# A hybrid attention and pooling layer on eight cores: earlier weight loads, two z blocks finished one tile later, the norm row on another queue, the last output tile in two halves

## The chip, the cores and the metric

The kernel runs on the 8 cores of one Trainium2 chip. Every core does the same work on its own 1,024 positions of the input and nothing is exchanged between cores. The metric is the device time of the slowest core, in microseconds (us).

## What is computed

The reference is one decoder layer on x of shape (2, 4096, 2048). Cut to what matters:

```python
h = rms_norm(x, norm_gain)
proj = einsum('bsd,de->bse', h, w_in)               # 16384 columns
q, k, v, z_attn, u_pool, z_pool, gates = split(proj)
# three dilated sliding window attentions of q, k, v, mixed by softmax denominators
y_attn = (attn * silu(z_attn)) @ w_branch_attn
# per group g: causal mean of u_pool over 2, 4, 8 or 16 positions, minus u_pool, times pool_maps[g]
y_pool = (pool * pool_scale * silu(z_pool)) @ w_branch_pool
merged = sigmoid(g_attn) * y_attn + sigmoid(g_pool) * y_pool
x = x + merged @ w_out
```

## The kernel before, in words

Each core takes 1,024 own positions and 2,048 positions ahead of them (the halo, needed by the dilated windows). Activations live in SBUF transposed, model dimension on partitions: `hTo` holds the own positions (with 16 of the halo ahead of them), `hTh` the halo.

**First stage, the part that the change touches.** x comes in tiles of 128 rows by 2,048 float32 (1 MB each): nine own tiles j = 0 to 8 (the ninth has 16 own rows and 112 halo rows), then 15 halo tiles. SP issues the x tiles (`issue_x`, L511) into four buffers during the own tiles. Tile j + 4 is issued when `x_scale` of tile j has freed its buffer. POOL issues the weight blocks (`load_w`, L484; 1 MB of float32 in DRAM, cast to bf16 on the way, four buffers `wr`), behind the small identity matrix `ident`. ScalarE's queue carries one small table of constants.

For every own tile, ScalarE squares and sums it (`x_square`, L538: one pass of 2,048 elements and two single-column steps), VectorE scales it into bf16 (`x_scale`, L552), TensorE transposes it in two halves into two PSUM banks (`x_turn`, L564), and VectorE copies the halves into `hTo` (`own_evict`, L576). The norm gain reaches all partitions through eight float32 matmuls of a one-row tile `grow` that SP loads first (L495).

The loop over own tiles (L751) writes the order of each engine's instructions out by hand. In pass j it issues: `x_square(j + 2)`, both halves of `x_turn(j)`, `x_scale(j + 1)`, both `own_evict(j)`, then the projections of tile j - 1 on two pooling blocks (`u_group`, L641: 16 matmuls of 128 columns each and one ScalarE copy). Every engine runs its own instructions in this order, so one that waits holds up all that follow it on that engine. Passes 5 and 6 end with `z_early` (L693): a projection of 512 columns on a z block, then on ScalarE the three steps of `silu` (Exp, Ln, Exp, L671), then one VectorE product, which also frees the PSUM bank. The projections share three PSUM banks `pp` in turn. By their count the z block of pass 6 takes the bank that the z block of pass 5 had.

The weights of the two pooling blocks are asked for ahead of the loop (L529), those of the two z blocks in passes 1 and 2 (L761). Each request names an x tile that must have landed before POOL issues it (`behind`), which keeps the order of the transfers.

After the own tiles, the order of work is set by a planner in the program (`Sched.op`, L58, and `pump`, L277): it keeps an estimated clock for every engine and each issuing queue and places the tasks of the halo tiles, of the pooling maps and of the attention between matmuls when their inputs are due by these estimates. TensorE then works through pooling, q, k, v, attention, gates and the merge.

**Last stage.** The output projection (L1226) runs over 4 column groups and 8 row tiles: 16 matmuls of 512 columns into one of four banks, one VectorE step that halves the sum and adds x, and one store of 256 KB by SP. When the last store has landed the program ends.

Names that the rows use: `s_jk` is the dumped output of `x_square` for own tiles, `s_stat` its statistics, `s_xn` the output of `x_scale`, `p_pnd` the banks of the transposes, `s_ua` the target of the `u_group` copy, `s_rr` the intermediate of `silu`, `s_zs` the finished z block, `s_pm` the pooling maps, whose load POOL issues as soon as x tile 8 has landed.

Of the kernel before, what the change touches and what calls it, by code (L numbers as in the profile page):

```python
# [8 lines left out]
ALU = mybir.AluOpType  # L9

D = 2048
KC = 16
# [7 lines left out]
PRE = 16  # L20

CQ, CK, CV, CZA, CU, CZP, CG = 0, 3072, 6144, 9216, 10240, 11264, 12288
# [282 lines left out]
def build_program(debug=False):  # L305
# [6 lines left out]
    gain = nc.dram_tensor("gain", [1, D], F32, kind="ExternalInput").ap()  # L312
# [4 lines left out]
    out_d = nc.dram_tensor("out", [TOWN, D], F32, kind="ExternalOutput").ap()  # L317
# [4 lines left out]
    with es:  # L322
# [5 lines left out]
        def place(name, shape, dt, at=None):  # L328
            n = 1
            for s in shape[1:]:  # L330
                n *= s
            nbytes = n * (4 if dt == F32 else 2)
            if at is None:
                at = pos[0]
                pos[0] += ((nbytes + 31) // 32) * 32
                assert pos[0] <= limit, (name, pos[0], limit)
            assert at + nbytes <= limit, (name, at, nbytes, limit)
            span[name] = (at, at + nbytes)
            return nc.alloc_sbuf_tensor_at("s_" + name, shape, dt, offset=at)
# [43 lines left out]
        grow = place("gr", [1, D], F32, at=aT_at)  # L383
# [26 lines left out]
        mT = zC.put("mT", [128, KC, TOWN], BF16)  # L410
        wo = [None] * 4
# [8 lines left out]
        xr_t = [zT.put(f"xr{i}", [128, 512], F32) for i in range(4)]  # L420
        ob_t = [zT.put(f"ob{i}", [128, 512], F32) for i in range(4)]
# [16 lines left out]
        S = Sched(nc, sems)  # L438
# [24 lines left out]
        def mm(out, lhsT, rhs, start, stop, n, reads, writes):  # L463
            S.op("pe", lambda t: t.matmul(out, lhsT=lhsT, rhs=rhs, start=start, stop=stop),  # L464
                 reads=reads, writes=writes, cost=n / 2400.0 + 0.0025)
# [12 lines left out]
        def stt(out, in0, scalar, in1, op0, op1, n, reads, writes, cost=None):  # L478
            S.op("dve", lambda v: v.scalar_tensor_tensor(out=out, in0=in0, scalar=scalar, in1=in1, op0=op0, op1=op1),  # L479
                 reads=reads, writes=writes, cost=cost if cost is not None else 0.16 + n * 0.00105)  # L480
# [10 lines left out]
        def load_wblock(col0, behind=()):  # L491
            return load_w(w_in, col0, behind)

        B_gr, B_of = Buf("gr"), Buf("of")
        S.op("sp", lambda s: s.dma_start(out=grow[:], in_=gain), writes=[B_gr], dsem="dc1", kb=8)  # L495
        S.op("dve", lambda v: v.memset(onef[:], 1.0), writes=[B_of])
        S.op("pool", lambda g: g.dma_start(out=ident[:], in_=idn_d), writes=[B_id], dsem="dc0", kb=64)
        B_gb = Buf("gb")
# [27 lines left out]
        x_op = {}  # L526
        for j in range(4):
            issue_x(j)
        w01 = [load_wblock(CU, [x_op[0]]), load_wblock(CU + 128, [x_op[1]])]  # L529

        XLATE = 5.0
        tile_task = {}
# [40 lines left out]
        def vcopy(o_ap, i_ap, n, reads, writes):  # L573
            S.op("dve", lambda v: v.tensor_copy(out=o_ap, in_=i_ap), reads=reads, writes=writes, cost=0.1 + n * 0.00058)  # L574

        def own_evict(j, half, pi):  # L576
            ks = slice(half * 8, half * 8 + 8)
            i_ap = tp_t[pi].rearrange("p (k c) -> p k c", c=128)
            if j < 8:
                vcopy(hTo[:, ks, j * 128:j * 128 + 128], i_ap, 1024, [pnd.B[pi]], [B_hO[j]])  # L580
            else:
                vcopy(hTo[:, ks, TOWN:TOWN + PRE], i_ap[:, :, 0:16], 128, [pnd.B[pi]], [B_hO[8]])
                vcopy(hTh[:, ks, THALO - 128:THALO - 16], i_ap[:, :, 16:128], 896, [pnd.B[pi]], [B_hH[15]])
            pnd.free(pi)
# [45 lines left out]
        def proj_own(wi, lo, n):  # L630
            return project(wi, lambda kc: hTo[:, kc, lo:lo + n], n, own_reads(lo, lo + n))
# [59 lines left out]
        B_zs = [Buf("zs0"), Buf("zs1")]  # L691

        def z_early(eb2, wi, m):  # L693
            i = proj_own(wi, PRE + 512 * m, 512)
            TK.acquire(rr)
            ri = rr.take("main")
            silu(i, ri)
            tt(zs_t[eb2][:, 512 * m:512 * m + 512], pp_t[i][:], rr_t[ri][:], ALU.mult, 512, [pp.B[i], rr.B[ri]],
               [B_zs[eb2]])
            rr.free(ri)  # L700
            pp.free(i)
# [38 lines left out]
        for q in range(4):  # L740
            i = pp.take("gain")
# [9 lines left out]
        for j in range(9):  # L751
            if j < 7:
                x_square(j + 2, bx[j + 2])
            turned = [x_turn(j, 0), x_turn(j, 1)]
            xn.free(slot[j])
            if j < 8:
                x_scale(j + 1, bx[j + 1])
            own_evict(j, 0, turned[0])
            own_evict(j, 1, turned[1])
            if j == 1 or j == 2:  # L760
                w01.append(load_wblock(CZP + (j - 1) * 128, [x_op[j + 2]]))  # L761
            if j:
                for blk in range(2):
                    u_group(blk, w01[blk], 128 * j - 128, 144 if j == 8 else 128)
            if j == 5 or j == 6:
                z_early(j - 5, w01[2 + j - 5], 0)
        acopy(hTh[:, :, THALO - PRE:THALO], hTo[:, :, 0:PRE], 256, [B_hO[0]], [B_hH[15]])
        S.op("pool", lambda g: g.dma_start(out=pm[:], in_=pmaps.rearrange("p (g e) -> p g e", g=8)),
             writes=[B_pm], dsem="dc3", kb=1024, behind=[x_op[8]])
# [383 lines left out]
        B_mT = [Buf(f"mT{i}") for i in range(KC)]  # L1153
        B_wo = [Buf(f"wo{i}") for i in range(4)]
        xr = Ring(xr_t, "xr")
        ob = Ring(ob_t, "ob")
        for b in [B_pT, B_wo[1]] + tga.B + tgp.B:
            inherit(b, B_hH)
        S.op("sp", lambda s: s.dma_start(out=pT[:], in_=pt_d.rearrange("p (e t) -> p e t", e=8)),
             reads=[B_ptd], writes=[B_pT], dsem="dp1", kb=2048)  # L1160
        S.op("dve", lambda v: v.tensor_scalar_mul(out=halfb[:], in0=cst[:, C_BG:C_BG + 32], scalar1=0.5),
             reads=[B_cst], writes=[B_halfb])
# [61 lines left out]
        banks = [(pp_t[i], pp.B[i]) for i in range(3)] + [(pS, B_pS)]  # L1224
        n_out = 0
        for cg in range(4):  # L1226
            cs = slice(512 * cg, 512 * cg + 512)
            for tt_ in range(8):
                ts_ = slice(128 * tt_, 128 * tt_ + 128)
                xi = xr.take("main")  # L1230
                xr.free(xi)
                S.op("act", lambda a, xi=xi, tt_=tt_, cs=cs: a.dma_start(
                    out=xr_t[xi][:], in_=xh[THALO + 128 * tt_:THALO + 128 * tt_ + 128, cs]),
                    writes=[xr.B[xi]], dsem=f"dr{xi}", kb=256)
                P, BP = banks[n_out % 4]
                n_out += 1
                for db in range(KC):
                    mm(P[:], mT[:, db, ts_], wo[cg][:, db, :], db == 0, db == KC - 1, 512, [B_mT[db], B_wo[cg]], [BP])
                oi = ob.take("main")
                ob.free(oi)  # L1240
                stt(ob_t[oi][:], P[:], 0.5, xr_t[xi][:], ALU.mult, ALU.add, 512, [BP, xr.B[xi]], [ob.B[oi]])
                S.op("sp", lambda s, oi=oi, ts_=ts_, cs=cs: s.dma_start(out=out_d[ts_, cs], in_=ob_t[oi][:]),
                     reads=[ob.B[oi]], dsem=f"do{oi}", kb=256)
        S.emit()
    return nc

# [87 lines left out]
```

How the kernel before makes its waits and increments, by code:

```python
        def run(ename, eng):  # L144
            w = waited[ename]
            for o in streams[ename]:
                for k, d in o.deps.items():
                    if d.eng == "pe" and ename == "pe" and not d.isdma:
                        continue
                    if w[k] < d.semval:
                        eng.wait_ge(sems[k], d.semval)
                        w[k] = d.semval
                ins = o.fn(eng)
                if o.signal:
                    ins.then_inc(sems[o.key], 16 if o.isdma else 1)
            for k, v in final.items():
                if w[k] < v:
                    eng.wait_ge(sems[k], v)
                    w[k] = v
```

## Time and profile before

| | |
|---|---|
| median of 3 runs | 1601.21 us (1600.38 to 1602.24) |
| the profiled execution's own time | 1585.82 us |
| its span on the slowest core, core 6 | 1584.3 us |
| spans of the eight cores, 0 to 7 | 1580.2, 1575.4, 1581.7, 1573.4, 1582.4, 1574.8, 1584.3, 1582.4 us |
| TensorE busy | 1549.4 us, 98% of the span |
| VectorE, ScalarE, GpSimd busy | 640.2, 602.4, 86.9 us |

Read it so: the span runs from the first to the last instruction of core 6. The profiled execution lies 1.5 us above its span and 15.4 us below the median of the three runs. TensorE is the engine with the least idle time, 34.9 us in the whole span; it was at half clock in some stretches of the first 120 us.

### The profile page before, as it was taken

To read this page: it belongs to the slowest core of one execution; us is meant where nothing else is said; L and a number is where in the kernel's file an instruction comes from. 1 tells how busy PE (TensorE), PEld (TensorE's weight loads), DVE (VectorE), ACT (ScalarE), POOL (GpSimd) and SP (SyncE) were. 2 spreads that over 40 slices of the span, in tenths; PEclk is the share of its full clock that TensorE was granted. 3 is DMA by queue.
4 is the path that set the end of the run, shared out by engine and by line. 5 is a ranking of instruction groups with operands and counts; after the bars stand their busy time and mean duration, and the time that the engine had idled before them with its cause. 6 is when DMAs were issued, how large, how long until landed. Compare 5 with 4: busy or idle time off the path is not lost.

```text
span 1584.3 us, 27008 instructions; the slowest of 8 cores (1573.4 to 1584.3 us)
## 1 busy us (share of the span) xinstructions
PE 1549.4 (98%) x10200; PEld 934.9 (59%) x10200; DVE 640.2 (40%) x839; ACT 602.4 (38%) x985; POOL 86.9 (5%) x168
## 2 busy tenths in 40 slices
PE   6899999999999999999999999999999999999998
PEld 4555668746874846848656864856544444444443
DVE  5677723165514445543165515454522111113221
ACT  4566535353434543455353435553641111110000
POOL 0000000000000000000000000000000101000000
PEclk9989999999999999999999999999999999999999
DMA  9798441123131143241123131143544565542893
GB/s 244 185 237 209 97 90 32 28 51 73 33 54 34 35 75 71 38 78 32 28 52 73 32 54 34 35 86 61 123 77 85 105 106 98 89 80 40 189 224 120
DMA packets 42929, 138.04 MB, mean 87 GB/s; under 512 B 7025, under 2 KB 8049, under 8 KB 39537
## 3 DMA queue, kind: packets, MB, share of 16 engines
q0 software_dynamic: 23552, 85.58, 32.1%
q1 hardware_dynamic: 14498, 42.29, 8.4%
q10 hardware_dynamic: 4752, 8.44, 1.9%
q8 instruction: 83, 1.36, 0.3%
q14 instruction: 44, 0.36, 0.1%
HBM read 206.86 MB, written 10.49 MB: 137 GB/s over the span
## 4 chain that ended last, share of the span: by engine, by line
PE 93%; DMA 3%; DVE 2%; ACT 1%; issue 1%; SPq 0%; DVEq 0%; ACTq 0%; POOLq 0%
PE p_pp L464 77%; PE p_pnd L464 6%; PE p_psc L464 5%; PE p_pS L464 4%; DMA s_xt<-xh 1%; DMA pt_spill<-s_pt 1%; DMA s_wr<-w_in 1%; PE p_pnd L568 1%; DVE s_ub L475 1%; ACT s_xn L545 0%; ACT s_rr L468 0%; DVE s_xn L479 0%; DVE s_hTo L574 0%; DVE s_aT L479 0%; ACT s_hTh L472 0%
## 5 line engine op out<-in xcount | busy, mean ns | idle before, releaser
L464 PE MATMUL p_pp<-s_hTo,s_wr 128*128 128x512 bf16 (+4 forms) x3616 | 769.7, 367 | 9.5 <-DMA s_wr<-w_in 5.3
L464 PEld LDWEIGHTS p_pp<-s_hTo,s_wr 128*128 128x128 bf16 x3616 | 343.6, 99 | 370.9 <-issue 26.6
L479 DVE SCALAR_TENSOR_TENSOR s_kS<-p_pp,s_cst,s_rr 128x512 bf16<-128x512 f32 (+1 forms) x96 | 94.7, 986 | 273.4 <-ACT s_rr L468 267.4
L464 PE MATMUL p_pp<-s_wr,s_hTo 128*128 128x256 bf16 x1536 | 175.4, 273 | 0.0
L464 PEld LDWEIGHTS p_pp<-s_wr,s_hTo 128*128 128x128 bf16 x1536 | 160.7, 118 | 6.4
L464 PE MATMUL p_pp<-s_wr,s_hTh 128*128 128x256 bf16 x1344 | 159.5, 273 | 0.0
L464 PE MATMUL p_pp<-s_hTh,s_wr 128*128 128x512 bf16 (+1 forms) x768 | 155.7, 353 | 0.0
L468 ACT ACTIVATE s_rr<-p_pS 128x512 f32<-128x512 f32 x144 | 83.6, 580 | 181.5 <-PE p_pS L464 174.1
L464 PEld LDWEIGHTS p_pp<-s_wr,s_hTh 128*128 128x128 bf16 x1344 | 145.3, 136 | 1.9
L468 ACT ACTIVATE s_rr<-s_rr 128x512 f32<-128x512 f32 x208 | 128.5, 618 | 19.1 <-ACT s_rr L468 0.4
L487 POOL DMA_DIRECT2D s_wr<-w_in x128 | 67.6, 529 | 1219.2 <-PE p_pp L464 764.0
L464 PEld LDWEIGHTS p_pp<-s_hTh,s_wr 128*128 128x128 bf16 x768 | 70.6, 98 | 75.9 <-issue 2.3
L479 DVE SCALAR_TENSOR_TENSOR s_tga<-s_tga,p_psc 128x512 f32<-128x512 f32 x32 | 22.0, 687 | 204.0 <-PE p_psc L464 204.0
L468 ACT ACTIVATE s_sq<-p_pp 128x512 bf16<-128x512 f32 x144 | 83.0, 576 | 54.9 <-PE p_pp L464 54.7
L468 ACT ACTIVATE s_tga<-p_pp,s_halfb 128x512 f32<-128x512 f32 x32 | 22.0, 687 | 166.7 <-PE p_pp L464 166.7
L464 PE MATMUL p_pp<-s_wo,s_mT 128*128 128x512 bf16 x384 | 84.2, 379 | 0.0
L468 ACT ACTIVATE s_E<-p_psc 128x512 bf16<-128x512 f32 x96 | 57.5, 599 | 59.5 <-PE p_psc L464 58.8
L479 DVE SCALAR_TENSOR_TENSOR s_qS<-p_pp,s_cst,s_rr 128x512 bf16<-128x512 f32 x48 | 48.5, 1010 | 61.4 <-ACT s_rr L468 60.9
L475 DVE TENSOR_TENSOR s_E<-s_E,s_mskb 128x512 bf16<-128x512 bf16 x96 | 40.8, 425 | 76.9 <-ACT s_E L468 76.7
L472 ACT CAST s_vSc<-p_pp 128x512 bf16<-128x512 f32 (+1 forms) x58 | 33.8, 582 | 97.0 <-PE p_pp L464 97.0
L479 DVE SCALAR_TENSOR_TENSOR s_xn<-s_xt,s_stat,s_gb 128x2048 bf16<-128x2048 f32 x24 | 56.3, 2350 | 25.8 <-ACT s_stat L468 24.5
L464 PEld LDWEIGHTS p_pp<-s_wo,s_mT 128*128 128x128 bf16 x384 | 37.6, 98 | 45.3
(75 smaller groups left out, 1205.0 us busy)
## 6 DMA issues: line engine op xcount, KB each, us to landing
s_wr<-w_in POOLq DMA_DIRECT2D x128, 512.0 KB, 5.5
s_xt<-xh SPq DMA_DIRECT2D x23, 1024.0 KB, 10.8
s_wr<-w_y POOLq DMA_DIRECT2D x16, 512.0 KB, 5.5
s_wo<-w_out POOLq DMA_DIRECT2D x16, 512.0 KB, 8.6
s_xr<-xh ACTq DMA_DIRECT2D x32, 256.0 KB, 7.8
out<-s_ob SPq DMA_DIRECT2D x32, 256.0 KB, 6.5
pt_spill<-s_pt SPq DMA_DIRECT2D x8, 256.0 KB, 6.6
s_pT<-pt_spill SPq DMA_DIRECT2D x1, 2048.0 KB, 12.9
```

What stands on the lines that cost most here:

```text
L464: S.op("pe", lambda t: t.matmul(out, lhsT=lhsT, rhs=rhs, start=start, stop=stop), reads=reads, writes=writes, cost=n / 2400.0 + 0.0025)
L468: S.op("act", lambda a: a.activation(out=out, in_=in_, func=func, **kw), reads=reads, writes=writes, cost=0.18 + n * 0.00085)
L472: S.op("act", lambda a: a.copy(out=out, in_=in_), reads=reads, writes=writes, cost=0.17 + n * 0.00083)
L475: S.op("dve", lambda v: v.tensor_tensor(out=out, in0=in0, in1=in1, op=op), reads=reads, writes=writes, cost=cost if cost is not None else ...
L479: S.op("dve", lambda v: v.scalar_tensor_tensor(out=out, in0=in0, scalar=scalar, in1=in1, op0=op0, op1=op1), reads=reads, writes=writes, co ...
L487: S.op("pool", lambda g: g.dma_start(out=wr[:, i], in_=src[row0:row0 + 128, :].rearrange("p (k c) -> p k c", k=KC)), behind=behind, writes ...
L568: S.op("pe", lambda t, kc=kc, k8=k8: t.transpose(tp_t[pi][:, k8 * 128:(k8 + 1) * 128], xn_t[ni][:, kc * 128:(kc + 1) * 128], ident[:]), re ...
```

## The change

Five edits. The one-row norm gain is loaded by ScalarE's queue and not by SP's. The first pooling weight block waits for no x tile, the second for tile 0 and not tile 1, and the two z weight blocks for tiles 2 and 3 and not for tiles 3 and 4. `z_early` is cut in two: the projection stays at the end of passes 5 and 6, while the `silu` steps and the product (`z_fin`) come in passes 6 and 7, between `own_evict` and the projections. The last of the 32 output tiles is computed in two halves of 256 columns, each in a bank of its order, with a step and a store of its own; the second store uses a semaphore of its own.

```diff
@@ -492,7 +492,7 @@
             return load_w(w_in, col0, behind)
 
         B_gr, B_of = Buf("gr"), Buf("of")
-        S.op("sp", lambda s: s.dma_start(out=grow[:], in_=gain), writes=[B_gr], dsem="dc1", kb=8)
+        S.op("act", lambda a: a.dma_start(out=grow[:], in_=gain), writes=[B_gr], dsem="dc1", kb=8)
         S.op("dve", lambda v: v.memset(onef[:], 1.0), writes=[B_of])
         S.op("pool", lambda g: g.dma_start(out=ident[:], in_=idn_d), writes=[B_id], dsem="dc0", kb=64)
         B_gb = Buf("gb")
@@ -526,7 +526,7 @@
         x_op = {}
         for j in range(4):
             issue_x(j)
-        w01 = [load_wblock(CU, [x_op[0]]), load_wblock(CU + 128, [x_op[1]])]
+        w01 = [load_wblock(CU), load_wblock(CU + 128, [x_op[0]])]
 
         XLATE = 5.0
         tile_task = {}
@@ -691,7 +691,9 @@
         B_zs = [Buf("zs0"), Buf("zs1")]
 
         def z_early(eb2, wi, m):
-            i = proj_own(wi, PRE + 512 * m, 512)
+            z_fin(eb2, m, proj_own(wi, PRE + 512 * m, 512))
+
+        def z_fin(eb2, m, i):
             TK.acquire(rr)
             ri = rr.take("main")
             silu(i, ri)
@@ -757,13 +759,15 @@
                 x_scale(j + 1, bx[j + 1])
             own_evict(j, 0, turned[0])
             own_evict(j, 1, turned[1])
+            if j == 6 or j == 7:
+                z_fin(j - 6, 0, zb)
             if j == 1 or j == 2:
-                w01.append(load_wblock(CZP + (j - 1) * 128, [x_op[j + 2]]))
+                w01.append(load_wblock(CZP + (j - 1) * 128, [x_op[j + 1]]))
             if j:
                 for blk in range(2):
                     u_group(blk, w01[blk], 128 * j - 128, 144 if j == 8 else 128)
             if j == 5 or j == 6:
-                z_early(j - 5, w01[2 + j - 5], 0)
+                zb = proj_own(w01[2 + j - 5], PRE, 512)
         acopy(hTh[:, :, THALO - PRE:THALO], hTo[:, :, 0:PRE], 256, [B_hO[0]], [B_hH[15]])
         S.op("pool", lambda g: g.dma_start(out=pm[:], in_=pmaps.rearrange("p (g e) -> p g e", g=8)),
              writes=[B_pm], dsem="dc3", kb=1024, behind=[x_op[8]])
@@ -1234,13 +1238,21 @@
                     writes=[xr.B[xi]], dsem=f"dr{xi}", kb=256)
                 P, BP = banks[n_out % 4]
                 n_out += 1
-                for db in range(KC):
-                    mm(P[:], mT[:, db, ts_], wo[cg][:, db, :], db == 0, db == KC - 1, 512, [B_mT[db], B_wo[cg]], [BP])
                 oi = ob.take("main")
                 ob.free(oi)
-                stt(ob_t[oi][:], P[:], 0.5, xr_t[xi][:], ALU.mult, ALU.add, 512, [BP, xr.B[xi]], [ob.B[oi]])
-                S.op("sp", lambda s, oi=oi, ts_=ts_, cs=cs: s.dma_start(out=out_d[ts_, cs], in_=ob_t[oi][:]),
-                     reads=[ob.B[oi]], dsem=f"do{oi}", kb=256)
+                parts = [(0, 512)] if (cg, tt_) != (3, 7) else [(0, 256), (256, 256)]
+                for part, (c0, cn) in enumerate(parts):
+                    if part:
+                        P, BP = banks[n_out % 4]
+                    for db in range(KC):
+                        mm(P[:, c0:c0 + cn], mT[:, db, ts_], wo[cg][:, db, c0:c0 + cn], db == 0, db == KC - 1, cn,
+                           [B_mT[db], B_wo[cg]], [BP])
+                    o_ap = ob_t[oi][:, c0:c0 + cn]
+                    stt(o_ap, P[:, c0:c0 + cn], 0.5, xr_t[xi][:, c0:c0 + cn], ALU.mult, ALU.add, cn, [BP, xr.B[xi]],
+                        [ob.B[oi]])
+                    cs = slice(512 * cg + c0, 512 * cg + c0 + cn)
+                    S.op("sp", lambda s, o_ap=o_ap, ts_=ts_, cs=cs: s.dma_start(out=out_d[ts_, cs], in_=o_ap),
+                         reads=[ob.B[oi]], dsem="dp2" if part else f"do{oi}", kb=cn // 2)
         S.emit()
     return nc
```

## Rows read from the trace of the kernel before

**Rows 1.** Engine busy time in two stretches: span, then PE, PEld, DVE, ACT, POOL; clock, DMA share, GB/s.

```profile
0.00:62.00 62.00, 40.27 (x401) 30.19 (x402) 36.02 (x35) 29.21 (x58) 3.50 (x10) 0.94 0.88 231
200.00:1420.00 1220.00, 1220.00 (x8162) 751.33 (x8161) 463.41 (x645) 485.65 (x781) 68.09 (x129) 1.00 0.34 62
```

**Rows 2.** Timeline, first 30 us: start us, us, engine, line, operation [idle before, releaser].

```profile
1.07 0.35 SPq L495 DMA_DIRECT2D s_gr<-gain  x1
1.48 28.28 SPq L522 DMA_DIRECT2D s_xt<-xh  x8
1.55 0.66 POOL L497 DMA_DIRECT2D s_ident<-idn  x1 [0.86 <-POOLq L306]
...
8.99 0.53 POOL L487 DMA_DIRECT2D s_wr<-w_in  x1 [6.78 <-DMA s_xt<-xh]
...
20.71 1.64 PE L464 MATMUL p_pp<-s_hTo,s_wr 128*128 128x128 bf16 x16 [0.27 <-DMA s_wr<-w_in]
27.39 1.87 PE L464 MATMUL p_pp<-s_hTo,s_wr 128*128 128x128 bf16 x16 [5.03 <-DMA s_wr<-w_in]
```

**Rows 3.** DMA issues of 0 to 2 us: KB, us to landing.

```profile
s_ident<-idn POOLq DMA_DIRECT2D x1, 32.0 KB, 10.7
```

**Rows 4.** DMA queues: packets, MB written, share; first 9 to 13.3 us, then 13.3 to 24.

```profile
q0 software_dynamic: 65, 0.01, 3.1%
...
q0 software_dynamic: 236, 0.90, 50.1%
q1 hardware_dynamic: 243, 1.73, 49.8%
```

**Rows 5.** Timeline of ScalarE and POOL, 45 to 53 us.

```profile
45.75 1.91 ACT L545 ACTIVATE s_jk<-s_xt 128x2048 bf16<-128x2048 f32 x1 [2.75 <-DMA s_xt<-xh]
...
48.55 0.61 ACT L468 ACTIVATE s_rr<-p_pp 128x512 f32<-128x512 f32 x1
...
50.21 0.53 POOL L768 DMA_DIRECT2D s_pm<-pmaps  x1 [20.60 <-DMA s_xt<-xh]
50.51 1.89 ACT L545 ACTIVATE s_jk<-s_xt 128x2048 bf16<-128x2048 f32 x1
```

**Rows 6.** Timeline of VectorE, 50 to 61 us.

```profile
50.71 0.69 DVE L475 TENSOR_TENSOR s_zs<-p_pp,s_rr 128x512 f32<-128x512 f32 x1 [4.17 <-ACT s_rr L468]
51.32 2.34 DVE L479 SCALAR_TENSOR_TENSOR s_xn<-s_xt,s_stat,s_gb 128x2048 bf16<-128x2048 f32 x1
...
58.11 2.34 DVE L479 SCALAR_TENSOR_TENSOR s_xn<-s_xt,s_stat,s_gb 128x2048 bf16<-128x2048 f32 x1
```

**Rows 7.** Timeline of TensorE, 51 to 66 us.

```profile
51.65 3.61 PE L464 MATMUL p_pp<-s_hTo,s_wr 128*128 128x512 bf16 x16 [1.06 <-DVE s_zs L475]
55.10 1.06 PE L568 MATMUL p_pnd<-s_ident,s_xn 128*128 128x128 bf16 x16
56.00 1.95 PE L464 MATMUL p_pp<-s_hTo,s_wr 128*128 128x128 bf16 x32
61.20 0.61 PE L568 MATMUL p_pnd<-s_ident,s_xn 128*128 128x128 bf16 x8 [3.26 <-DVE s_hTo L574]
...
63.34 2.92 PE L464 MATMUL p_pp<-s_hTo,s_wr 128*128 128x144 bf16 x23 [0.74 <-DVE s_hTo L574]
```

**Rows 8.** Two stretches of 2 us; the third number from the right is the granted clock.

```profile
32.00:34.00 2.00, 2.00 (x37) 2.00 (x35) 1.80 (x1) 0.87 (x4) 0.00 (x0) 0.95 1.09 252
66.00:68.00 2.00, 2.00 (x18) 1.36 (x16) 1.82 (x2) 0.92 (x3) 1.55 (x3) 0.91 0.05 8
```

**Rows 9.** Timeline of TensorE, the first halo wait.

```profile
111.62 1.01 PE L568 MATMUL p_pnd<-s_ident,s_xn 128*128 128x128 bf16 x8 [3.59 <-DVE s_xn L479]
```

**Rows 10.** The tail: VectorE's last step, stores of 1570 to 1585 us, and a run of 256-column matmuls.

```profile
1577.55 0.69 DVE L479 SCALAR_TENSOR_TENSOR s_ob<-p_pS,s_xr 128x512 f32<-128x512 f32 x1 [2.76 <-PE p_pS L464]
...
out<-s_ob SPq DMA_DIRECT2D x3, 256.0 KB, 2.5
...
202.54 3.66 PE L464 MATMUL p_pp<-s_wr,s_hTo 128*128 128x256 bf16 x32
206.03 1.91 PE L464 MATMUL p_pp<-s_wr,s_hTh 128*128 128x256 bf16 x16
```

## The prediction

> **What bounds the kernel now.** I read the stretches first, because a whole-span average hides the stages. From 200 to 1420 us TensorE is busy all the time, and there no edit of this change does anything. In the first 62 us it is busy 40.27 us [rows 1]: here, and in the few microseconds behind the last matmul, is all that the change can reach.
>
> Then the timeline of that stretch. The first weight block is hardly late (0.27 us), the second is late by 5.03 us [rows 2]. But a stall counts only if it reaches the end of the stage. The DMA engines have a share of 0.88 over the whole 62 us [rows 1], and x tile 7 is squared the moment it lands (45.75 us, behind a wait of 2.75 us for it) while tile 8 has landed by 50.21 us, when the load that waits for it is issued [rows 5]. So up to 50 us the stage runs at the pace of the transfers: nine x tiles and four weight blocks of 1 MB each have to come in before it, in whatever order. What follows 50 us is a chain of engines. TensorE waits 1.06 us for the z product, 3.26 us and 0.74 us for VectorE's copies [rows 7], and those copies are late since VectorE held `x_scale` of tiles 7 and 8 behind the two z products (50.71 then 51.32 us) [rows 6]. The last group of own matmuls starts at 63.34 us [rows 7], and I take that start, corrected for the clock, as the end of the stage.
>
> **The norm row on ScalarE's queue.** SP's first x transfer starts at 1.48 us because the row was issued ahead of it at 1.07 us [rows 2]. It now starts 0.41 us sooner, and as the stage waits for transfers up to tile 8 I take the whole 0.4 us off its landing. The bound on the other side is 0: if the engines share HBM with seven other cores the start may not matter. ScalarE has nothing to do until x tile 0 lands, so its two issues are covered, and the row itself is issued at the same time as before. If ScalarE's issue were slower, the eight gain matmuls would hide it: they are done long before the first transpose needs TensorE.
>
> **The weights one tile sooner.** POOL's queue is served in order. The identity, 32 KB, issued at 1.55 us [rows 2], took 10.7 us to land [rows 3]; between 9 and 13.3 us that queue moved 65 packets with 0.01 MB, so only the identity's [rows 4]. The first block, issued at 8.99 us [rows 2], was behind it and could not have gained more than about 2 us from an earlier request. Between 13.3 and 24 us the two queues moved 50.1% and 49.8% [rows 4]: while a weight block is on its way the x tiles get half. So the second block lands about 2 us sooner (5.03 us of wait becomes about 3), x tiles 2 to 6 land up to 1.5 us later, and tiles 7 and 8, behind which all four blocks lay already, land where they did. Value on the path: 0. Its bounds: 2 us gained (the whole shift of the blocks) and 1.5 us lost (that of the tiles). I take 0 because the sum of bytes ahead of tile 8 is the same. All three stalls before 50 us then change places without reaching the end.
>
> **The z blocks finished a pass later.** This moves four instructions per block: three on ScalarE, one on VectorE. On ScalarE, the steps of the first z block ran from 48.55 us, in the gap before `x_square` of tile 8, and cost that square only 0.3 us (50.51 against 50.21) [rows 5]. After the change they are queued behind that square, because pass 6 issues `x_square(8)` first. Worked out: tile 8 has landed at 50.2; from the start of a square to the first silu step it is 2.80 us [rows 5], less 0.3 us because the two `u_group` copies that lay between now come after the silu, so 2.5, which gives 52.7. From the first silu step to the product it is 50.71 - 48.55 = 2.16 us, 54.86 [rows 5, 6]. From the product to the second z block's matmuls 51.65 - 50.71 = 0.94 us, since they take the same PSUM bank: 55.8 [rows 6, 7]. Less 0.4 us for the earlier tile: 55.4, against 51.65 before. That is what the move costs: TensorE waits for the bank 4.8 us where it waited 1.06, and behind that wait in its queue stand the transposes of tile 7, the projections of tile 6 and all of tile 8.
>
> What it gains: `x_scale` of tile 7 no longer waits for the first product (2.8 us sooner, but its transposes stand behind the z matmuls), and `x_scale` of tile 8, at 55.6 and not 58.11 us, is finished before TensorE can use it. From the z matmuls on: 3.45 us to the transposes, 0.90 to the projections, 1.81 for these, which start at once, [rows 7] and then the transposes of tile 8 follow without the wait of 3.26 us. For them, their copies and the release I take 2.0 us: it was 63.34 - 61.20 = 2.14 with the copies of tile 7 in between [rows 7]. The last group then starts at 55.4 + 3.45 + 0.90 + 1.81 + 2.0 = 63.56 us, against 63.34: a tie, 0.2 us lost.
>
> **The clock.** After the wait of 5.03 us, 16 matmuls of 128 columns took 1.87 us where 32 take 1.95 later: 1.2 GHz and not 2.4 [rows 2, 7]. Full clock was back by about 32.2 us (a mean of 0.95 from 32 us) [rows 8], 4.8 us after work began again. In the stage's end, half clock lasted until 66.36 us (0.91 over 66 to 68) [rows 8], so the last group lost (66.36 - 63.34) / 2 = 1.5 us. The wait for the bank, now about 4.8 us, is like that first wait: I expect the second z block to run at half clock for 4.8 us and lose 2.4 us, and full clock at the last group, since no long wait is left before it. Net 0.9 us lost. If the clock holds instead, 1.5 us is gained. Stage: 0.2 + 0.9 = 1.1 us lost.
>
> **After the stage.** All work shifts together. The planner's clocks move alike for engines and queues, so I expect the same order of halo tiles, and the wait of 3.59 us at 111.62 [rows 9] remains. Cost 0; its bounds are that wait removed, with the half clock behind it (another 2.8 us by the same reasoning as above), or the same added.
>
> **The last tile in halves.** Sixteen more matmuls but as many columns: 32 of 256 columns take 206.03 - 202.54 = 3.49 us against 3.45 for 16 of 512 [rows 7, 10], 0.04 lost. VectorE's last step is 0.69 us for 512 columns [rows 10]; for half I take 0.42, 0.27 us gained. The last store, 2.5 us for 256 KB [rows 10], has half the bytes; no row shows how much of it is fixed, so its half saves between 0 and 1.25 us. At the 231 GB/s of the early stretch [rows 1] the bytes take 1.1 of the 2.5 us, so I take half of that, 0.5. Together 0.7 us gained, 0.2 to 1.5 by the bounds. The Trainium skill, "DMA: Bandwidth & Descriptors", section "Anatomy of one DMA — SWDGE (gpsimd) path", gives a fixed 2.0 us and the bytes at 436 GB/s. By it 128 KB less would save an estimated 0.3 us and not 0.5, and the tail would gain 0.5 us. It is a fit for the software queue, this store is on the hardware one, and no row here shows a half-sized store.
>
> **Sum.** 1.1 lost, 0.7 gained: 0.4 us slower in the profiled execution, 1585.82 to 1586.2. That execution is 15.4 us below the median of the three runs; I carry the difference over to it: 1601.2 + 0.4 = 1601.6 us. A measurement of this kernel can tell about 0.2%, 3.2 us, from no change.
>
> **The rivals.**
> - *The clock holds or the z block loses less* (0.18). Against it stands the wait of 5.03 us, for it that the wait of 3.26 us in the stage's end cost less than half of that, 1.5 us. Then 1.5 - 0.2 = 1.3 us are gained in the stage and 0.7 in the tail: 1599.2 us.
> - *Faster through the halo* (0.22). `x_scale` of tile 8 frees its buffer 2.5 us sooner, so the next halo tile is asked for sooner and at a time when the DMA engines are idle. If that carries down to 111.62 us, the 3.59 us wait and 2.8 us of half clock go [rows 9]: 1601.6 - 6.4 = 1595.2 us. Against it: the later tiles are issued when their buffers come free, not one by one with this.
> - *Slower through the transfers* (0.14). With weights on the way without a break, x tiles get half from 13 us on [rows 4]. If the mix also costs throughput and tile 8 lands later by one transfer's worth, (50.21 - 1.48) / 13 = 3.7 us [rows 2, 5], the whole chain of passes 6 to 8 hangs on it one for one: 1605.3 us. It decides from 2.8 us (1604.4 us). For it: TensorE's order now has nothing between tile 8's landing and the z block. Against: the same bytes.
> - *It does nothing* (0.08): the silu steps find a gap ahead of tile 8's square after all and only the tail is gained, 1600.5 us.
> - *The forecast* (0.38), by itself 1600 to 1604.6 us by the bounds of the gain row, the clock and the tail.
>
> Faster by over 0.2% is below 1598.0: the halo case and 0.02 of the clock's, 0.24. Slower is above 1604.4: the transfers and 0.04 of the forecast's edge, 0.18. The rest, 0.58, is within. The range takes in the centres of both outer cases: 1595 to 1606.
>
> **What would show it.** `x_square` of tile 8 before the first silu step on ScalarE; the silu at about 52.5 us; the second z block at about 55.4 us, behind a wait of near 5 us for the product, and at half clock; no 3.26 us wait before tile 8's transposes; the last group at about 66 us with full clock. The second weight block's wait at 3 us and not 5.03. The wrong points would be a z block before 54 us, a tile 8 that lands before 49 or after 52 us, or a wait at 111 us that is gone.

## The result, and the profile after

| | before | after |
|---|---|---|
| median, runs of this comparison | 1600.83 us (1600.38 to 1602.24) | 1584.56 us (1584.47 to 1585.16) |
| ratio, with its 95% interval | | 0.9898 [0.988, 0.9916] |
| profiled execution: its time, span | 1585.82, 1584.3 us | 1585.16, 1583.4 us |

The change makes the kernel 16 us faster: the forecast of 1601.6 us was wrong, and so was its range. (Executions in which one die ran over 1% slower than the other are left out of the ratios, which compare means, and those of 1630 us and more also out of the medians and counts; the executions left are called undisturbed.) Yet the two profiled executions differ by 0.7 us only. So the gain is not in the difference of these two traces. It is in what separates the profiled execution of before from its own median, and for that the kernel before had to be profiled once more. First the spans and mean clocks by core of that second profile of before (its time 1599.85 us):

```profile
core 3: 1579.9 us, clock 0.995
core 4: 1598.3 us, clock 0.977
core 5: 1597.2 us, clock 0.977
core 6: 1582.3 us, clock 0.994
```

The same view of after:

```profile
core 4: 1583.4 us, clock 0.992
```

Six cores of before are where all cores of after are. Cores 4 and 5 are 15 us or more longer than any of these, at a lower clock. The stretches of before's core 4, in the second profile (us; span, busy time and count of PE, PEld, DVE, ACT, POOL; clock, DMA share, GB/s), show where:

```profile
58.00:60.00 2.00, 0.34 (x7) 0.17 (x4) 2.00 (x2) 0.27 (x1) 0.00 (x0) 1.00 0.00 0
60.00:62.00 2.00, 0.40 (x5) 0.43 (x6) 1.90 (x3) 0.00 (x0) 0.00 (x0) 0.82 0.00 0
62.00:64.00 2.00, 1.47 (x14) 1.18 (x12) 1.36 (x5) 0.00 (x0) 0.00 (x0) 0.50 0.53 147
70.00:72.00 2.00, 2.00 (x11) 0.94 (x10) 1.90 (x2) 1.82 (x5) 0.00 (x0) 1.00 1.09 180
74.00:76.00 2.00, 2.00 (x11) 0.87 (x9) 2.00 (x2) 1.82 (x4) 0.00 (x0) 0.81 1.10 111
80.00:100.00 20.00, 20.00 (x133) 12.49 (x132) 14.94 (x15) 12.35 (x22) 1.05 (x2) 0.81 0.90 226
74.00:234.00 160.00, 160.00 (x980) 96.91 (x978) 95.24 (x96) 82.09 (x135) 8.48 (x16) 0.81 0.66 152
240.00:300.00 60.00, 60.00 (x485) 46.37 (x484) 23.31 (x35) 31.26 (x47) 1.76 (x4) 1.00 0.23 42
```

and the same stretches of its core 3:

```profile
80.00:100.00 20.00, 20.00 (x154) 12.82 (x152) 15.70 (x16) 13.47 (x23) 1.05 (x2) 1.00 0.95 211
74.00:234.00 160.00, 153.93 (x1069) 96.62 (x1067) 103.52 (x107) 90.99 (x151) 9.54 (x18) 0.99 0.71 162
```

Read it from the top. TensorE idles in the 3.26 us wait before tile 8's transposes [rows 7], the clock falls to half (1.2 GHz), comes back to full (2.4 GHz) by 70 us, and at about 73 us falls to a level between the two, 0.81, for 160 us. TensorE is busy all the while (160.00 of 160), so every matmul is paid in full: 133 are done between 80 and 100 us where core 3 does 154. The bill is 160 x 0.19 = 30 us of clock. Core 3 idles 6.1 us in the same stretch, in waits that a slower TensorE doesn't have, and loses about 2 us to half clock, so about 22 us are left to explain a difference in span of 18.4; the cores differ by some us among themselves in any case.

After (core 4, its slowest) has no such stretch. These rows answer to [rows 1, 8]:

```profile
0.00:62.00 62.00, 42.19 (x383) 32.30 (x384) 35.26 (x33) 28.55 (x56) 3.52 (x10) 0.89 0.90 237
200.00:1420.00 1220.00, 1218.11 (x8156) 749.65 (x8154) 463.22 (x645) 485.56 (x781) 68.07 (x129) 1.00 0.35 62
40.00:50.00 10.00, 7.13 (x77) 6.17 (x76) 7.51 (x7) 6.71 (x18) 0.00 (x0) 0.76 1.01 275
58.00:80.00 22.00, 20.55 (x191) 13.60 (x190) 16.86 (x23) 12.60 (x24) 2.65 (x5) 1.00 0.65 126
```

TensorE's timeline of after, which answers to [rows 7, 9]:

```profile
56.42 3.61 PE L464 MATMUL p_pp<-s_hTo,s_wr 128*128 128x512 bf16 x16 [1.08 <-DVE s_zs L475]
62.55 1.06 PE L568 MATMUL p_pnd<-s_ident,s_xn 128*128 128x128 bf16 x16
64.41 11.51 PE L464 MATMUL p_pp<-s_hTo,s_wr 128*128 128x144 bf16 x80 [0.80 <-DVE s_hTo L574]
111.37 1.01 PE L568 MATMUL p_pnd<-s_ident,s_xn 128*128 128x128 bf16 x8 [4.03 <-DVE s_xn L479]
```

The 3.26 us wait is gone, the last group starts where it did, and the clock is full from 58 to 80 us. ScalarE and VectorE in the same stretch [rows 5, 6]:

```profile
50.86 1.91 ACT L545 ACTIVATE s_jk<-s_xt 128x2048 bf16<-128x2048 f32 x1 [0.95 <-DMA s_xt<-xh]
53.36 0.58 ACT L468 ACTIVATE s_rr<-p_pp 128x512 f32<-128x512 f32 x1
55.48 0.69 DVE L475 TENSOR_TENSOR s_zs<-p_pp,s_rr 128x512 f32<-128x512 f32 x1 [0.78 <-ACT s_rr L468]
56.09 2.34 DVE L479 SCALAR_TENSOR_TENSOR s_xn<-s_xt,s_stat,s_gb 128x2048 bf16<-128x2048 f32 x1
```

The first 30 us of after [rows 2]:

```profile
1.06 23.00 SPq L522 DMA_DIRECT2D s_xt<-xh  x7
2.20 0.55 POOL L487 DMA_DIRECT2D s_wr<-w_in  x1
19.52 1.75 PE L464 MATMUL p_pp<-s_hTo,s_wr 128*128 128x128 bf16 x16
25.66 1.86 PE L464 MATMUL p_pp<-s_hTo,s_wr 128*128 128x128 bf16 x16 [4.39 <-DMA s_wr<-w_in]
```

And the tail [rows 10]: VectorE's last two steps.

```profile
1573.48 0.42 DVE L479 SCALAR_TENSOR_TENSOR s_ob<-p_pS,s_xr 128x256 f32<-128x256 f32 x1 [1.05 <-PE p_pS L464]
1575.94 0.42 DVE L479 SCALAR_TENSOR_TENSOR s_ob<-p_pp,s_xr 128x256 f32<-128x256 f32 x1 [2.03 <-DMA out<-s_ob]
```

The last step waits 2.03 us for the store of the first half: both halves stand in one output buffer, which the program counts as one. The forecast had not seen this wait. What it costs is read from the start of the last tile's matmuls to the end of the span. In the first profile of before and in after these matmuls start so:

```profile
1573.62 3.62 PE L464 MATMUL p_pS<-s_wo,s_mT 128*128 128x512 bf16 x16
```

```profile
1571.26 1.91 PE L464 MATMUL p_pS<-s_wo,s_mT 128*128 128x256 bf16 x16
```

From there to the end it is 10.7 us in before and 12.1 in after (10.6 and 12.1 in the mean of the cores): the halves lose 1.5 us.

### The profile page after: what moved, and what is told of

The parts are those of the page before. It is cut to its first block, busy times and chain, and to the rows that moved or that the text cites. A ratio compares the mean times of both kernels' runs of the same rounds, so it can differ in the third digit from the quotient of the medians.

```text
span 1583.4 us, 27047 instructions; the slowest of 8 cores (1577.0 to 1583.4 us)
## 1 busy us (share of the span) xinstructions
PE 1545.1 (98%) x10216; PEld 935.8 (59%) x10216; DVE 639.8 (40%) x840; ACT 602.3 (38%) x985; POOL 86.9 (5%) x168
## 4 chain that ended last, share of the span: by engine, by line
PE 90%; DMA 4%; DVE 2%; ACT 2%; issue 1%; SPq 0%; DVEq 0%; ACTq 0%
PE p_pp L464 74%; PE p_pnd L464 6%; PE p_psc L464 5%; PE p_pS L464 3%; DMA s_xt<-xh 3%; DMA pt_spill<-s_pt 1%; DVE s_ub L475 1%; ACT s_xn L545 1%; PE p_pnd L568 1%; ACT s_rr L468 1%; DVE s_xn L479 0%; DMA s_rot<-s_qS 0%; DMA s_rot<-s_kS 0%; ACT s_jk L545 0%; DVE s_kS L475 0%
## 5 line engine op out<-in xcount | busy, mean ns | idle before, releaser
L464 PE MATMUL p_pp<-s_wo,s_mT 128*128 128x512 bf16 (+1 forms) x400 | 86.1, 375 | 0.0
```

## The experiments

They ran in four sets, each on one chip with runs of the kernel before among them: the first on chip 2, the second on chip 14, the third on chip 1, the fourth on chip 1 again, 20 minutes later. The theory that came out of the first set is **theory C**: the 3.26 us wait in front of tile 8's transposes lets the clock fall to half, it comes back inside work that leaves TensorE no idle time, and out of that pairs of cores go to 0.81. Its rivals are told where an expectation names them. In the sums below an execution counts as having the 0.81 stretch if both cores of a pair (0 and 1, 2 and 3, 4 and 5, 6 and 7) have a mean clock below 0.982.

**before_again**: no edit.

> The kernel before, unchanged, timed as if it were a change. Theory A (the 16 us of the result come from the program): it is within 0.2% of the kernel before, all its executions lie at 1600 to 1602 us, and its spans are those of the first profile, about 1584 us, with the rest outside the span. Theory B (most of the 16 us is a property of some executions, not of the program): among its executions there are some near 1585 us and some near 1601 us, or all shift together with those of the kernel before, and the spans of the long ones show where the 16 us lie, on which cores and at which clock.

1600.86 us against 1600.64; ratio 0.9999 [0.9967, 1.0031]. Of the 11 undisturbed executions 10 have one to three pairs with the stretch and take 1599.9 to 1601.9; the eleventh has none and takes 1582.34. So the first profile of before was of the rare kind, without the long stretch, and most of the 15.4 us is this stretch.

**after_again**: the change, no edit.

> The changed kernel once more. Theory A: ratio 0.990, 1585 us against 1601 us, in every round. Theory B: the ratio is between 0.997 and 1.003 once both kernels are run in the same rounds, and the spans of both are alike.

1585.15 us (1583.46 to 1585.96), ratio 0.9894 [0.9879, 0.9908]; none of 5 executions has the stretch.

**z_only**: only the later finish of the two z blocks.

```diff
         def z_early(eb2, wi, m):
-            i = proj_own(wi, PRE + 512 * m, 512)
+            z_fin(eb2, m, proj_own(wi, PRE + 512 * m, 512))
...
+            if j == 6 or j == 7:
+                z_fin(j - 6, 0, zb)
...
-                z_early(j - 5, w01[2 + j - 5], 0)
+                zb = proj_own(w01[2 + j - 5], PRE, 512)
```

> Only the z blocks are finished a pass later. By my prediction's chain: the second z block starts at 55.8 us, the wait before the transposes of tile 8 is gone, the last own group starts at 64 us, 0 to 1.5 us slower in the span. Theory A asks one of the edits to carry some 16 us outside the span: if it is this one, the time is 1585 us; if not, 1601 us. Theory B: within 2 us of the kernel before.

1584.58 us, ratio 0.9892 [0.9878, 0.9906]: the whole gain is this edit's. Its slowest core, 3, on TensorE and then by stretches:

```profile
55.70 6.19 PE L464 MATMUL p_pp<-s_hTo,s_wr 128*128 128x512 bf16 x16 [4.76 <-DVE s_zs L475]
66.27 4.10 PE L464 MATMUL p_pp<-s_hTo,s_wr 128*128 128x144 bf16 x41 [0.80 <-DVE s_hTo L574]
```

```profile
58.00:60.00 2.00, 2.00 (x6) 0.68 (x5) 0.00 (x0) 0.00 (x0) 0.00 (x0) 0.50 0.57 102
62.00:64.00 2.00, 2.00 (x40) 2.00 (x37) 1.38 (x2) 1.82 (x4) 0.00 (x0) 1.00 0.00 0
80.00:100.00 20.00, 20.00 (x148) 12.61 (x147) 15.08 (x15) 12.90 (x22) 1.06 (x2) 1.00 0.99 215
```

The wait for the bank and the half clock behind it are as forecast (4.8 us; 2.4 us lost, here 6.19 - 3.61 = 2.6). But the clock comes back at 61 us, ahead of the transposes and projections of tiles 6 to 8, and stays.

**tail_only**: only the last tile in halves, as the change has it.

> Only the last output tile in two halves. The profile of the changed kernel shows VectorE's last step behind a wait of 2.03 us for the first half's store, since both halves lie in one buffer. Expected in the span: nothing gained, 0 to 1 us lost. Theory A: if this edit carries the 16 us (the last store and the end of the program lie here), 1585 us; theory B: 1600 to 1602 us where the kernel before has that too.

1601.76 us, ratio 0.9998 [0.9962, 1.0034]; 9 of 10 executions with the stretch. It touches nothing before 1500 us, and the stretch is there. From the start of the last tile's matmuls to the end it is 11.5 us in the mean of the cores, 0.9 more than in before.

**warm_before**: the kernel before with 16 useless matmuls where the wait was.

```diff
+            if j == 8:
+                for _ in range(16):
+                    mm(psc_t[0][:], wr[:, w01[0], 0, :], hTo[:, 0, PRE:PRE + 512], True, True, 512,
+                       [B_wr[w01[0]]] + own_reads(PRE, PRE + 512), [psc.B[0]])
```

> The kernel before with 16 matmuls of 512 columns more, of no use, into an idle bank ahead of the transposes of tile 8, where TensorE waits 3.26 us. They keep TensorE busy through the wait and change nothing else in its order. Theory C (what costs the 16 us is the drop to half clock before the last own group and the return to full clock inside the dense stretch behind it, after which a pair of cores is granted 0.81 for some 160 us): no drop at 61 us, no stretch of 0.81, 1582 to 1586 us. Rival D (the order of the z steps on ScalarE and VectorE, or the load of the vector engines beside the matmuls, calls the 0.81): 1600 us and a pair at 1598 us as before.

1581.91 us (1581.14 to 1582.84), ratio 0.9886 [0.9872, 0.9899]. Its TensorE, core 6:

```profile
59.49 3.40 PE L464 MATMUL p_psc<-s_hTo,s_wr 128*128 128x512 bf16 x15
62.73 0.61 PE L568 MATMUL p_pnd<-s_ident,s_xn 128*128 128x128 bf16 x8
64.75 5.61 PE L464 MATMUL p_pp<-s_hTo,s_wr 128*128 128x144 bf16 x47 [0.65 <-DVE s_hTo L574]
```

Nothing starts sooner; the idle time is only filled, the clock is 1.00 from 54 to 82 us on all cores, and 18 us go. What is left is the time of the kernel before in the executions that have no stretch (1581.7 to 1582.3 us, four of them). This is the run that settles the place. It doesn't tell the idle time from the half clock behind it: the matmuls take away both.

**cold_z**: z_only, with two useless VectorE products in front of tile 8's copies, so that a wait comes back: not the one before tile 8's transposes, but one before the last own group, right behind them.

```diff
+            if j == 8:
+                for n in (2048, 1024):
+                    S.op("dve", lambda v, n=n: v.tensor_tensor(out=junk[:, 0:n], in0=gb[:, 0:n], in1=gb[:, 0:n],
+                                                               op=ALU.mult), reads=[B_gb], writes=[B_jk], cost=0.0)
```

> The z blocks finished a pass later, and two VectorE products of 2048 and 1024 elements more, of no use, between the second z product and the copies of tile 8: some 3.5 us, in which TensorE has nothing to do. That puts a wait of about 4 us back ahead of the last own group. Theory C: the clock falls at about 65 us and is back at about 70 us, in the dense stretch; a pair of cores at 0.81 for some 160 us in most executions, about 1600 us (0 to 3 us more for the work itself). Rival D: 3.5 us for the work and 1.5 for the half clock, 1588 to 1590 us, and no stretch of 0.81.

Median 1604.77 us, ratio 1.0006 [0.9974, 1.0038]. Six of eight undisturbed executions have the stretch and take 1603.8 to 1606.4, two have not and take 1588.3 and 1589.0. The gain of z_only is gone: the two products cost about 4 us by themselves (1588.3 and 1589.0 against 1584.6 of z_only, on another chip) and bring back 17. The profiled execution is one of the two without the stretch, so its trace shows the wait and the half clock only (core 3):

```profile
70.08 6.24 PE L464 MATMUL p_pp<-s_hTo,s_wr 128*128 128x144 bf16 x39 [3.94 <-DVE s_hTo L574]
```

```profile
72.00:74.00 2.00, 2.00 (x19) 2.00 (x17) 1.24 (x1) 0.28 (x1) 1.05 (x2) 0.50 0.03 8
```

**tail_fixed**: the change, with the second half of the last tile in the next output buffer (`ob.take` inside the loop over the halves).

> The changed kernel, with the second half of the last tile in the next output buffer and not in the first half's. Expected: VectorE's last step follows the last matmuls by 0.3 us and no longer waits 2.03 us for the first store; from the last matmul to the end of the span about 1 us less than in the changed kernel; total 1584 us against 1585, which the timing may not tell apart. Rival: the store of the second half ends the span at the same time whichever buffer it comes from, 0 us.

1583.24 us (1581.7 to 1584.37), ratio 0.9893 [0.9879, 0.9906]. VectorE's last step now waits for its matmuls:

```profile
1575.06 0.42 DVE L479 SCALAR_TENSOR_TENSOR s_ob<-p_pp,s_xr 128x256 f32<-128x256 f32 x1 [1.25 <-PE p_pp L464]
```

That step waits 2.03 - 1.25 = 0.8 us less. From the start of the last tile's matmuls to the end it is 10.6 us in the mean of the cores, against 12.1 in after and 10.6 with the whole tile in before: the 1.5 us are back, and nothing more. The medians, on different chips, differ by 1.9.

**silu_first**: tail_fixed, with the first z block's `silu` ahead of `x_square(8)`, and its product right behind `x_scale(7)`.

```diff
+            if j == 6 or j == 7:
+                TK.acquire(rr)
+                zr = rr.take("main")
+                silu(zb, zr)
...
+            if j == 6:
+                z_mul(0, 0, zb, zr)
```

> As tail_fixed, and the three silu steps of the first z block ahead of the square of tile 8 on ScalarE (their place before the change), with the product behind the scaling of tile 7 and ahead of the copies of tile 6 on VectorE. My chain then gives the second z block at 51.7 us and the last own group at about 60 us against 64.4 in the changed kernel, with no wait long enough for the clock: 3 to 4 us less, 1580 to 1582 us. Rival: the halo tiles wait longer instead (the wait near 111 us grows by what is gained), 1584 us. If the 0.81 comes back with the z block at its old time (rival D), 1600 us.

1580.34 us (1580.1 to 1582.02), ratio 0.9879 [0.9864, 0.9894], 2.9 us below tail_fixed on the same chip (2.3 by the means). Core 7, TensorE:

```profile
55.12 3.61 PE L464 MATMUL p_pp<-s_hTo,s_wr 128*128 128x512 bf16 x16 [0.51 <-DVE s_zs L475]
63.20 3.02 PE L464 MATMUL p_pp<-s_hTo,s_wr 128*128 128x144 bf16 x36 [0.89 <-DVE s_hTo L574]
```

The wait for the bank is down to 0.51 us; the last group starts at 63.2 us in the mean of the cores (64.0 in tail_fixed), later than I had expected, since passes 4 and 5 were later.

**w_only**: only the weight blocks one x tile sooner, third set.

```diff
-        w01 = [load_wblock(CU, [x_op[0]]), load_wblock(CU + 128, [x_op[1]])]
+        w01 = [load_wblock(CU), load_wblock(CU + 128, [x_op[0]])]
...
-                w01.append(load_wblock(CZP + (j - 1) * 128, [x_op[j + 2]]))
+                w01.append(load_wblock(CZP + (j - 1) * 128, [x_op[j + 1]]))
```

> Only the four weight requests one x tile sooner. The second block's wait goes from about 5 to 3 or 4 us. The wait of 3.26 us ahead of tile 8's transposes stays, and with it the return to full clock inside the dense stretch. Theory C: most executions at about 1600 us with a pair of cores at 0.81. Rival E (the weights are what frees the pairs, by spreading the cores' early waits): 1585 us.

1587.81 us, against 1583.70 of before: ratio 1.0027 [1.0016, 1.0039], slower by 4 us. In this set before itself had no 0.81 stretch in any of its 20 undisturbed executions, so its runs compare the rest of the kernels and nothing of theory C. Core 5, ScalarE and TensorE:

```profile
57.67 1.89 ACT L545 ACTIVATE s_jk<-s_xt 128x2048 bf16<-128x2048 f32 x1
```

```profile
48.73 6.90 PE L464 MATMUL p_pp<-s_hTo,s_wr 128*128 128x128 bf16 x48
68.36 0.61 PE L568 MATMUL p_pnd<-s_ident,s_xn 128*128 128x128 bf16 x8 [3.26 <-DVE s_hTo L574]
```

Tile 8 is squared behind the first z block's `silu`, which waits for TensorE, which is late from passes 4 and 5. Square and last group are both 4.7 us later than in before (mean of the cores: 51.0 to 55.7 us, 64.2 to 68.9).

**gwz**: the change without the halved tile, third set.

> The changed kernel without the halves of the last tile. Against the z blocks alone it shows the norm row and the weights; against the changed kernel the halves. By my terms: within 1 us of 1584.9 on the first comparison; and since the halves as built wait for the first store, the changed kernel is no better than this one, 1584 to 1585 us.

1584.83 us, ratio 1.0015 [0.9999, 1.0032]: without the stretch in before, nothing is gained. One of its 11 executions does have the stretch (cores 0 and 1, 1597.68 us), so the change does not rule it out; without that one it is 1.0 us slower than before by the means.

**halo_warm**: silu_first with 16 useless matmuls in the halo wait [rows 9], third set.

> silu_first, with 16 matmuls of 512 columns more, of no use, ahead of the transposes of the halo tile for which TensorE waits 4.4 us near 110 us. The clock should no longer fall there: 2 to 3 us less on the cores that have the wait, up to 3.5 us more on any that has not; 1579 us against 1581. Rival: it does not matter since a later wait takes it up, 1581 us.

1581.80 us, ratio 0.9988 [0.9979, 0.9997]. The clock is full from 80 to 200 us on all cores, and no gain over silu_first is to be seen, which took 1580.34 and 1580.92 us in other sets. The two were not run in one set, so a difference of 1 to 2 us can't be told.

**w_only_2, warm_before_2, silu_first_2**: the fourth set.

> The weight edit alone, on another chip. Theory C (the 3.26 us wait before tile 8's transposes lets the clock fall, and it returns inside the dense stretch, from where pairs of cores go to 0.81 for some 160 us): this kernel keeps that wait, so where the kernel before is at about 1601 on this chip, it is too, or up to 5 us above, with pairs of cores at a mean clock of 0.977; where before is at about 1584, it is at 1584 to 1589. Theory E (any edit that moves the start of the pass shifts the cores against each other and so takes the 0.81 away): 1584 to 1590 on either kind of chip.

> The kernel before with 16 matmuls more, whose result nobody reads, ahead of tile 8's transposes. Theory C: 1581 to 1583 on either kind of chip, no pair at 0.977; on a chip on which before is at 1584 only 0 to 3 us are gained. Theory E: as before on this chip, since the start of the pass is where it was.

> The version with the second output half in a buffer of its own and the first z block's silu ahead of tile 8's squares, beside the others on one chip. Theory C: 1580 to 1582 on either kind of chip, within 2 us of the kernel before with the 16 matmuls; gain over before about 19 us where before has the 0.81 stretches, 2 to 3 us where not.

Before had the stretch again here, in 12 of 13 executions (median 1600.85 us). w_only_2: median 1603.49 us, ratio 1.0003 [0.9961, 1.0044]; 7 of 9 undisturbed executions with the stretch (1603.0 to 1604.9), two without (1585.65, 1586.54). Its core 4:

```profile
66.00:68.00 2.00, 1.34 (x13) 1.15 (x11) 0.99 (x3) 0.00 (x0) 0.00 (x0) 0.50 0.93 393
80.00:100.00 20.00, 19.91 (x139) 13.02 (x139) 14.92 (x16) 11.20 (x18) 0.53 (x1) 0.81 0.96 224
```

The start of the pass was moved and the wait kept, and the stretch is there: theory E falls. warm_before_2: 1580.87 us, ratio 0.9876 [0.986, 0.9893]. silu_first_2: 1580.92 us, ratio 0.9877 [0.9862, 0.9892]. So silu_first beats the kernel before in this set and is about 4 us below the change in the first, and filling one wait of the kernel before with waste does as much as all its edits.

Put together, undisturbed executions with the stretch, of all:

| | first, second and fourth set | third set |
|---|---|---|
| wait of 3 to 4 us close ahead of the last own group kept or put back | 77 of 86 | 0 of 26 |
| wait gone or filled | 0 of 28 | 1 of 21 |

The 86 are of before and before_again (59), tail_only (10), w_only_2 (9) and cold_z (8).

So the wait is a cause of the stretch: with it filled the stretch is gone (second and fourth set), with one put back it is there again (second set). It is not the only condition, as the third set shows.

## Why the prediction was wrong

**The step that failed** is the last line of the sum: "That execution is 15.4 us below the median of the three runs; I carry the difference over to it". I took 15.4 us for an offset outside the chain that no edit could reach. It is the 0.81 stretch, which the profiled execution of before had escaped in its long form, and the wait that sets it off is one that the change removes. The forecast had "no 3.26 us wait" right and priced that wait at its own length and 1.5 us of half clock. It was worth 19 us more: in the first set before takes 1601.1 us in the mean with the stretch and 1582.1 without, and the change takes 1584.9.

A sign stood in the first profile of before. Its core 6, by stretches:

```profile
74.00:78.00 4.00, 4.00 (x34) 2.85 (x33) 3.65 (x4) 3.08 (x5) 0.53 (x1) 0.82 1.04 142
78.00:80.00 2.00, 2.00 (x12) 1.01 (x10) 1.51 (x3) 0.59 (x2) 0.00 (x0) 0.81 1.05 184
```

All eight cores showed that level between 74 and 94 us, for 6 to 15 us. Cores 4 to 7 showed it again near 140 us, for 4 to 10 us: cores 4, 6 and 7 behind the halo wait and its half clock, core 5 without either, together with its partner 4. Cores 6 and 7 also had it near 466, 678 and 940 us, where TensorE had been busy without a break: about 36 us on each in all. Two of these on core 6:

```profile
134.00:142.00 8.00, 8.00 (x35) 3.59 (x33) 7.37 (x9) 2.31 (x4) 0.53 (x1) 0.81 0.98 292
678.00:682.00 4.00, 4.00 (x17) 1.65 (x16) 1.38 (x2) 1.70 (x3) 0.00 (x0) 0.81 0.80 133
```

I looked at [rows 8] up to 68 us and stopped where half clock ended.

**The span, apart from that, looks forecast well, and that is in part luck.** The forecast had the profiled execution 0.4 us slower; it was 0.7 us faster. But the one of before was lengthened by the short pieces at 0.81. Against executions of before without any pair below 0.982, in the same set, the change is 2.8 us slower (1584.9 of five against 1582.1 of three, by the means). The tail accounts for 2.2 us of the miss: 1.5 lost where 0.7 was to be gained. On chip 1, where before had no 0.81 stretch either, gwz, which lacks the halves, was 1.1 us slower by the medians. Part by part:

- *Norm row*: SP's first transfer at 1.06 us, 0.42 sooner, as forecast. Its effect was not tried alone.
- *Weights, "Value on the path: 0"*: right inside the change, wrong alone. The second block's wait is 4.39 us and not 3, since it landed 1.7 us sooner but the first group also began 1.2 us sooner (19.52 against 20.71). With the z edit, tile 8 is squared at 50.1 us in the mean of the cores (51.0 before), as the sum of bytes says. Without it the edit costs 4 us, outside my bounds of 2 gained and 1.5 lost: these counted the tiles' landing only, and not that the delay of passes 4 and 5 reaches tile 8's square through the `silu` that stands ahead of it on ScalarE.
- *z blocks*: the order came as forecast, square before `silu` (50.86, then 53.36 against 52.7), second z block at 56.42 against 55.4, last group at 64.41 against 63.56. In z_only the wait was 2.4 to 5.4 us over the cores (forecast 4.8). In the change it was 1.08, because TensorE reached that point later, at 55.3 us: the weights edit had delayed passes 4 and 5. So the z block ran at full clock on that core (3.61 us), and the 2.4 us of half clock weren't lost at that place.
- *Clock*: after loses it between 24 and 50 us, while the stage waits for transfers. Only core 6 loses it at the z block. The mean is 0.89 over the first 62 us against 0.94, and yet the last group starts no later (next point).
- *After the stage*: the halo wait stays, 4.03 us against 3.59, and the halo rival falls. The last group starts at 64.06 us in the mean of the cores against 64.24: a tie, as forecast.
- *Tail, 0.7 us gained*: wrong in sign. In the change 1.5 us are lost from the last tile's first matmul to the end, since the second half waits for the first half's store; with a buffer of its own (tail_fixed) nothing is gained or lost. tail_only is at 1.0 within 0.4%. The half store lands in 2.3 us where 256 KB took 2.5, so a half saves 0.2 us and not 0.5. By the Trainium skill, "DMA: Bandwidth & Descriptors", section "Anatomy of one DMA — SWDGE (gpsimd) path", it would save an estimated 0.3 us; the trace agrees with that fit to 0.1 us.

Of the rivals none named this. The clock rival (1599.2 us) had its sign right and its reason half right: the stage's end at full clock. It reckoned with two levels of the clock and with a loss that ends when full clock is back. Its number, 1599.2 us, is still 14.6 us off.

**What stays open.** Why some pairs go to 0.81 and others, with the same wait and the same return, don't; why the stretch lasts 162 to 163 us in all three traces that have it (second profile of before, tail_only, w_only_2) and 4 to 15 us at a time in the first profile of before; why chip 1 had it in none of 20 executions of before and 20 minutes later in 12 of 13 (whether it was the same piece, the results don't say). The halo wait is as long as the other one, and half clock follows it too (a mean of 0.83 over 100 to 120 us on core 7 of silu_first). Only in the first profile of before does 0.81 come behind it, for 4 to 10 us. So a wait with half clock ahead of dense work is not enough by itself, and the pieces near 466, 678 and 940 us had no such wait ahead of them; what else the place at 60 us has was not tried. Nor was it tried whether it matters what the other cores do at the same moment.

## What to carry to other kernels

When the profiled execution's own time is off the median by more than the runs scatter, it is a different kind of execution: look at every core's span and clock in all the runs, and take a profile of the common kind before costing anything. Price a TensorE wait in front of a long dense stretch not only by its length but by the granted clock behind it, on every core: here it was 160 us at 0.81; the cheap test is to fill it with matmuls nobody reads. And an edit that is free beside another (weights sooner beside `silu` later) can cost 4 us alone, so bounds belong to the queue order they were worked out for.

## What the runs showed of the hardware

TensorE's granted clock has a held level of 0.81, on both cores of a pair together, for 162 to 163 us from about 73 us on, with TensorE busy nearly all the time before, in and behind it. It stands in four of the 16 traces, two of before, tail_only and w_only_2, all with the wait kept; w_only and cold_z, with a wait too, don't show it. Matmuls slow down by as much. All matmuls of one form, 80 to 100 us, second profile of before, core 4 and then core 3 (count, busy us, mean ns):

```profile
L464 PE MATMUL p_pp<-s_hTo,s_wr 128*128 128x347 bf16 x46 | 9.1, 353 | 0.0
```

```profile
L464 PE MATMUL p_pp<-s_hTo,s_wr 128*128 128x347 bf16 x44 | 7.2, 312 | 0.0
```

Per matmul that is 198 against 164 ns, a factor of 1.21; 1 / 0.81 is 1.23. The duration printed for one, 353 against 312 ns, grows by less, a factor of 1.13.
